# The third weight sum of an FFN unit made on GpSimd, and the first unit's products reordered

### What does this kernel compute?

```python
def swiglu(h, w_in, w_out):
    gu = h @ w_in
    gate, up = gu[..., :D_FF], gu[..., D_FF:]
    return (jax.nn.silu(gate) * up) @ w_out

x = x + 0.5 * swiglu(rms_norm(x, g[0]), ffn_w_in[l, 0], ffn_w_out[l, 0])
...
return rms_norm(x, final_norm)
```

### What does the change do?

Five things: (1) the third weight sum (S3) of every unit moves from VectorE to GpSimd, behind the fourth sum of the next unit. (2) In each FFN's first unit (number 2) the products run as 1, 2, 5, 6, 3 instead of 5, 1, 2, 6, 3; TensorE waits for the sums of the inputs only before product 5, and ScalarE takes the snapshots in the new order, the fifth's behind the second SiLU. (3) GpSimd's first sum of unit 3 waits for the split sums of the inputs and no longer for the split of the fourth pair. (4) In two stages ScalarE squares a tile before it makes the product input of it, instead of after. (5) The stores of the final result are all issued by SyncE; before, ScalarE issued every second one of the second half.

```diff
@@ products_of
+    if u == PLAIN:
+        return [(n, s, u) for n in (1, 2, 5, 6, 3)]
@@ sync
-            def store(q, k):
-
-                sp.wait_ge(s_fin, q * DT + k + 1)
-                sp.dma_start(out[k][:, HALVES[q]], X[:, k, HALVES[q]]).then_inc(s_out, 16)
-
-            for k in range(DT):
-                store(0, k)
-            for k in range(0, DT, 2):
-                store(1, k)
+            for q, side in enumerate(HALVES):
+                for k in range(DT):
+                    sp.wait_ge(s_fin, q * DT + k + 1)
+                    sp.dma_start(out[k][:, side], X[:, k, side]).then_inc(s_out, 16)
@@ gpsimd
+            def sum3(s, u):
+
+                loaded(s, u, S3)
+                tt(raw(s, u, S3), raw(s, u, S3), raw(s, u, S3, 0), ALU.add).then_inc(s_sum3, 1)
+
@@ gpsimd, unit_sums (first_units and second_units likewise)
                     pool.wait_ge(s_prod, DONE[3, s, u - 2])
                     sum4(s, u)
+                    sum3(s, u - 1)
+                sum3(s, last)
@@ gpsimd, first_units
-                pool.wait_ge(s_wlo, STEP["pair", s, 3])
+                pool.wait_ge(s_t_lo, 4 * s + 4)
                 sum1(s, 3)
@@ scalar, first_units
                 unit_g_hi(s, 0)
+                copy_first(s, 2)
+                unit_hi(s, 3, 3)
+                silu(s, 1)
                 copy_fifth(s, 2)
-                unit_hi(s, 3, 3)
-                copy_first(s, 2)
-                silu(s, 1)
                 unit_g_hi(s, 1)
@@ scalar, kv_and_product_input
+                square(N_KV, d)
                 if d < 4:
                     product_input(FFN1A, d)
-                square(N_KV, d)
@@ scalar, ahead of FFN1B
+                    square(N_IN1B, d - 1)
                     product_input(FFN1B, d - 1)
-                    square(N_IN1B, d - 1)
@@ scalar, end
-            for k in range(1, DT, 2):
-                act.wait_ge(s_fin, DT + k + 1)
-                act.dma_start(out[k][:, HALVES[1]], X[:, k, HALVES[1]]).then_inc(s_out, 16)
@@ vector
-            def sum3(s, u):
-
-                a = place(unit_slot(s, u, S3))
-                dve.wait_ge(s_ld[load_slot(("unit", s, u, S3))], LOADED["unit", s, u, S3])
-                tt(WR[:, a, 1, :], WR[:, a, 1, :], WR[:, a, 0, :], ALU.add).then_inc(s_sum3, 1)
-
@@ vector, units (first_units, last_unit and second_units likewise)
                     slots_lo("unit", s, u + 1, 2)
-                    sum3(s, u)
                     slots_lo("unit", s, u + 1, 3)
@@ tensor, unit
                 if u == PLAIN:
+                    unit_product(1, s, u)
+                    unit_product(2, s, u)
                     pe.wait_ge(s_t_lo, 4 * s + 4)
+                    unit_product(5, s, u)
+                    pe.wait_ge(s_snap, snap(s, u, FIRST))
+                    unit_product(6, s, u)
+                    pe.wait_ge(s_snap, snap(s, u, FIFTH))
+                    unit_product(3, s, u)
+                    return
```

More of the change, by code:

```diff
@@ L227, in snap @@
 def snap(s, u, n):
-    return 3 * units_before(s, u) + n + 1
+    return 3 * units_before(s, u) + ((FIRST, FIFTH, SIXTH).index(n) if u == PLAIN else n) + 1
 G_IN0A, G_S5, G_IN0B, G_KV, G_IN1A, G_DQ, G_IN1B, G_FIN = (8 * i for i in range(8))
@@ L1088, in first_units @@
                 sum4(s, 3)
+                sum3(s, 2)
                 for u in range(4, 11):
@@ L1094, in first_units @@
                     sum4(s, u)
+                    sum3(s, u - 1)
+                sum3(s, 10)
             def second_units(s):
@@ L1105, in second_units @@
                 sum4(s, 12)
+                sum3(s, 11)
                 unit_sums(s, 13, 21)
@@ L2109, in first_units @@
                 gate_scale(s, 0)
-                sum3(s, 2)
                 gate_up(s, 0)
@@ L2173, in second_units @@
                 slots_lo("unit", s, 12, 2)
-                sum3(s, 11)
                 slots_lo("unit", s, 12, 3)
@@ L2698, in unit_product @@
                     last = three(bank[:, HALVES[side]], WS[:, a, 0, j * P:(j + 1) * P], WS[:, a, 1, j * P:(j + 1) * P],
-                                 h8(False, s, j, 0, b), h8(False, s, j, 1, b), j == 0 and n in (1, 5))
+                                 h8(False, s, j, 0, b), h8(False, s, j, 1, b), j == 0 and n in ((1, 2) if u == PLAIN else (1, 5)))
                 last.then_inc(s_prod, 1)
```

### Where does the old version spend its time?

The page is one execution under the profiler, slowest core; times in us unless marked ns, Lnnn a source line. Parts: engine busy times, 40 slices in busy tenths (PEclk is TensorE's granted clock), DMA queues, the critical chain, the costliest instruction groups (busy, mean ns, idle before and its releaser), DMA issues.

```text
span 1731.8 us, 26778 instructions
## 1 busy us (share of the span) xinstructions
PE 1704.3 (98%) x10767; PEld 1498.8 (87%) x10767; DVE 1257.6 (73%) x1475; ACT 799.6 (46%) x1233; POOL 637.0 (37%) x456
## 2 busy tenths in 40 slices
PE   9999999997999999999999999999999999999998
PEld 6888877886889998999889989998877799889986
DVE  7877888648667874886778767875775878548853
ACT  6242333347435542454455533543575555325532
POOL 8997373016014635451225204521200345025401
PEclk9999999999999999999999999999999999999999
DMA  6365546599433643563345534652411335445541
GB/s 204 122 170 142 164 128 182 164 326 322 131 100 111 188 146 113 172 182 123 109 133 174 173 103 147 190 166 73 146 37 49 97 120 162 140 128 177 169 130 62
DMA packets 115787, 254.47 MB, mean 147 GB/s; under 512 B 25968, under 2 KB 36336, under 8 KB 114640
## 3 DMA queue, kind: packets, MB, share of 16 engines
q1 hardware_dynamic: 104032, 236.53, 43.9%
q0 software_dynamic: 2592, 13.51, 2.3%
q10 hardware_dynamic: 9040, 2.72, 0.6%
HBM read 229.65 MB, written 23.07 MB: 146 GB/s over the span
## 4 chain that ended last, share of the span: by engine, by line
PE 85%; DVE 7%; ACT 3%; issue 2%; DMA 2%; SPq 1%; POOL 0%; DVEq 0%; POOLq 0%; ACTq 0%
PE bank L2452 27%; PE bank L2453 27%; PE bank L2454 27%; PE bank L2912 1%; DMA w_slots_raw<-wunit 1%; DVE w_split L1766 1%; PE bank L2609 1%; DVE w_slots L2005 1%; PE bank L2891 1%; DVE g_split L1780 0%; DMA x_res<-xT 0%; SPq L617 0%; PE bank L2482 0%; PE bank L2904 0%; DVE h_products_raw L2034 0%
## 5 line engine op out<-in xcount | busy, mean ns | idle before, releaser
L2005 DVE TENSOR_TENSOR w_slots<-w_slots_raw,w_slots 128x1024 fp32r<-128x1024 f32 (+1 forms) x311 | 380.0, 1227 | 156.7 <-ACT w_slots L1392 110.4
L2452 PE MATMUL bank<-h_products,w_slots 128*128 128x256 f32 (+1 forms) x1720 | 491.5, 286 | 0.5 <-DVE w_slots L2005 0.2
L2453 PE MATMUL bank<-h_products,w_slots 128*128 128x256 f32 (+1 forms) x1720 | 491.0, 285 | 0.0
L2454 PE MATMUL bank<-h_products,w_slots 128*128 128x256 f32 (+1 forms) x1720 | 491.0, 285 | 0.0
L1392 ACT ACTIVATE w_slots<-w_slots_raw 128x1024 fp32r<-128x1024 f32 (+1 forms) x311 | 293.8, 968 | 245.0 <-DVE w_slots_raw L2012 129.5
L2452 PEld LDWEIGHTS bank<-h_products,w_slots 128*128 128x128 f32 x1720 | 329.9, 192 | 4.1 <-ACT fifth_product L1428 1.1
L2453 PEld LDWEIGHTS bank<-h_products,w_slots 128*128 128x128 f32 x1720 | 330.0, 192 | 2.2
L2454 PEld LDWEIGHTS bank<-h_products,w_slots 128*128 128x128 f32 x1720 | 330.0, 192 | 1.6
L1766 DVE TENSOR_TENSOR w_split<-w_raw,w_split 128x1024 fp32r<-128x1024 f32 x98 | 165.3, 1695 | 84.5 <-ACT w_split L1187 83.8
L1059 POOL TENSOR_TENSOR w_slots_raw<-w_slots_raw 128x512 f32<-128x512 f32 x60 | 103.9, 1731 | 311.1 <-DMA w_slots_raw<-wunit 288.1
L2452 PE MATMUL bank<-g_tiles,w_slots 128*128 128x512 f32 (+1 forms) x539 | 208.2, 386 | 0.0
(11 more groups left out here) (380 smaller groups left out, 2836.2 us busy)
## 6 DMA issues: line engine op xcount, KB each, us to landing
w_slots_raw<-wunit SPq DMA_DIRECT2D x180, 512.0 KB, 3.8
w_raw<-wstream SPq DMA_DIRECT2D x98, 512.0 KB, 3.9
w_slots_raw<-wout SPq DMA_DIRECT2D x66, 512.0 KB, 4.1
w_slots_raw<-wunit SPq DMA_DIRECT2D x60, 256.0 KB, 4.4
op_slot<-s_ops SPq DMA_DIRECT2D x5, 2048.0 KB, 11.0
s_ops<-ops_out SPq DMA_DIRECT2D x16, 512.0 KB, 3.1
op_slot<-s_ops POOLq DMA_DIRECT2D x3, 2048.0 KB, 13.8
s_ops<-c_pow POOLq DMA_DIRECT2D x8, 512.0 KB, 5.3
```

The costliest lines, as they stand in the source:

```text
L2005: tt(slots(False, key, 1), slots(True, key, 1), slots(False, key, 0).bitcast(F32), ALU.subtract).then_inc(s_wlo, 1)
L2452: mm(bank, hi, x_hi, start=start, stop=True, skip_group_check=True)
L2453: mm(bank, hi, x_lo, start=False, stop=True, skip_group_check=True)
L2454: return mm(bank, lo, x_hi, start=False, stop=True, skip_group_check=True)
```

### How fast was the old version?

| | |
|---|---|
| time, median of 3 runs | 1736.9 us (1733.56 to 1736.91) |
| profiled execution | 1733.56 us |
| its span | 1731.8 us |
| TensorE (PE) busy | 1704.3 us, 98% |
| VectorE (DVE) busy | 1257.6 us, 73% |
| ScalarE (ACT) busy | 799.6 us, 46% |
| GpSimd (POOL) busy | 637.0 us, 37% |

### What was expected?

TensorE was taken to bound the kernel where the change acts. Terms -0.3 +0.3 +0.5 +0.7 gave +1.2 us beside 1736.9 us; the likeliest time was named as 1737.8 us, range 1734.5 to 1740.8 us.

### Did it help?

New time over old: 1.0073, so slower.

The changed kernel takes 1748.4 us (median; 1745.2 to 1750.28) beside 1736.8 us: ratio 1.0073, 95% interval 1.0054 to 1.0091, so 9 to 16 us slower. The forecast was 1737.8 us, no change, in a range from 1734.5 to 1740.8 us.

A forecast was written before the change was run, and what follows sets the result against it.

The forecast's parts named there:

- the new order of the products: Third unit of three stages: TensorE has no gap at its start, so reordering buys nothing; 0.3 us cost in all.
- the later snapshot: Reordered unit: its second snapshot comes just in time, costing 0 to 0.2 us in each of three stages.
- Third sums, steady part: Units: GpSimd works about 7.9 of 10.1 us and keeps pace; TensorE was not waiting, so the gain is almost nothing.
- The feared way to a loss: Every unit: VectorE's splits stretch 0.5 us each until TensorE waits a tenth of a us per unit, 6 us, giving 1743 us.
- the gap of 0.11 us that was to be saved: Near 1585, the chain by the third sum ends in this TensorE gap; three such gaps, at most 0.3 us together.
- GpSimd's earlier start, ahead of the last FFN: GpSimd does four sums about 2.4 us earlier, slowing VectorE's pair splits towards 1.7 us: +0.7 us.
- Square before product input: Ahead of the last FFN: the square sum moves forward, a gain of 0.2 us.
- Stores: At the end: eight issues on one queue instead of four on each, 0.39 us an issue, end later: +0.7 us.

### Why was the prediction wrong?

**The main cause.** The kernel became 12 us slower, and half of that is the new order of the products in the first unit of each FFN (1, 2, 5, 6, 3 instead of 5, 1, 2, 6, 3). With that order put back and all else kept, the changed kernel went from 1748.4 to 1742.6 us; a second pair of kernels that differ in it alone, run on one chip, gave 5.9 us. The forecast had 0.3 us for it. It argued that TensorE does not wait for the sums of the inputs at that point, so that a new order buys nothing, and priced the later snapshot at up to 0.2 us per FFN. Both hold: the snapshot waits are 0.18, 0.19 and 0.15 us. The missed step is who else waits for the moved product. Product 5 is the only reader of a weight slot, and the load of unit 4's first blocks waits for it. As third product it let that load start 2.9 us later against the unit's start (4.5 instead of 1.6 us). GpSimd's sums of unit 4 then ended 13.2 instead of 11.3 us behind that start, and VectorE's split ran beside GpSimd's next work in 2.23 us instead of 1.23 us. With the order put back the split was as slow (2.24 us), but the sums were on time and TensorE did not wait. Behind it in VectorE's queue stood the 0.42 us addition that frees a bank, and TensorE waited 0.93, 0.94 and 0.58 us for it in the three FFNs and 0.72, 0.73 and 0.72 us a unit later. Each such gap costs some 0.2 us beyond the idle time shown, as the weight loads' idle time tells (1.14 us where the products' is 0.93 us). The six gaps add up to 4.6 us, the snapshots to 0.5 us; with 0.2 us more for each gap this gives an estimate of 6.3 us, beside the 5.8 and 5.9 us measured. The rest of the 12 us is, by the runs, 2.8 us for GpSimd's earlier start (with the squares ahead of FFN1A), 1.5 us for the squares ahead of the last FFN, and 1.4 us for the third sums and the stores together; the last three are each near the noise.

**Order and third sums together.** The new order alone in the kernel before cost 3.0 us; in the kernel with the third sums on GpSimd it cost 5.9 us. The two intervals overlap, but the traces go the same way: TensorE's waits for it are 2.5 us in the one and 5.1 us in the other. A late start and a longer queue on GpSimd meet on the same splits: the three behind the small addition took 5.89 us in the changed kernel, and the next gap followed.

**Third sums, steady part: right.** The forecast said that GpSimd keeps pace and TensorE sees nothing of it, since the middle units have room. In a middle unit TensorE stayed busy 10.00 of 10 us. With only the third sums on GpSimd and the stores on one queue left of the change, the kernel took 1737.0 us, ratio 1.0010 (1.0000 to 1.0020). The feared way to a loss, that VectorE's splits stretch until TensorE waits a tenth of a us in every unit, went half way: the splits took 440.3 instead of 380.0 us in all, 1.0 us more per unit on average, but no wait in every unit came of it. Wrong by a little: the gap of 0.11 us that was to be saved is gone in that kernel, but two of 0.43 us stand at the start of the second halves of FFNs.

**GpSimd's earlier start, ahead of the last FFN: mechanism right, size wrong.** The forecast had 0.7 us. GpSimd starts its sums of unit 3 some 2.3 us earlier, and its four sums (the third among them) now run beside all of VectorE's splits there: the two of the pairs take 3.44 instead of 2.35 us, the next three 6.23 instead of 5.14 us. The stretch from TensorE's restart to the spread of the norm (a product that copies the norm's factors to all partitions, and waits for VectorE's splits) went from 10.16 to 12.34 us in the kernel with the order and the squares put back: 2.2 us, of which the forecast counted a third. With the start put back as well (and the squares ahead of FFN1A) it was 10.15 us again, and the ratio fell from 1.0026 to 1.0010, though these two intervals just overlap.

**Square before product input: wrong sign.** The forecast gave it a gain of 0.2 us, because the sum of squares starts earlier. It had no term for the product input, which comes later for seven of the eight tiles. For these seven, VectorE stands waiting for the product input, 1.31 instead of 0.79 us each, ahead of the addition that makes the next tile of the residual. The last tile comes later and TensorE waits 2.70 instead of 1.35 us. Put back, this gave 1.5 us, which is not clear of noise; made alone in the kernel before, it cost 3.0 us, of which the traces show 1.3 us of wait and 0.6 us of clock.

**Clock.** The forecast had no term for it. Behind the wait of 2.70 us the granted clock was 0.50 for some 7 us. It would seem to cost 3.5 us but did not: with the slow splits the spread waits for VectorE anyway. From restart to spread it took 12.43 us with the clock down in the changed kernel, and 12.34 us at full clock in the kernel with order and squares put back; with the squares alone put back it took 12.33 us with the clock down for some 3.5 us. The Trainium skill, "TensorE: Matmul & The Clock Gate", Part 1, says that TensorE drops to 1.2 GHz when it has been idle; this trace agrees, with a granted clock of 0.50, half of 2.4 GHz, behind the wait. That the same code ahead of the last FFN, with waits of 1.35 and 1.21 us, saw the fall in one profiled execution and not in another is left unexplained.

**Stores: about right.** Forecast 0.7 us. All on one queue, the last store's issue ends 1.4 us behind VectorE's last result, where it was 0.4 us: 1.0 us. The forecast took 0.39 us for one issue; the last eight took 3.76 us, 0.47 us each. The stores were not put back apart.

**The sum.** The forecast's terms add up to 1.2 us over 1736.9 us, which is 1738.1 us, not the 1737.8 us that it named; nothing hangs on the difference.

**What does not belong to the change.** The profiled execution of the kernel before was its fastest, 1733.6 us beside a median of 1736.8. A TensorE wait of 1.3 us at 1240 to 1250 us, absent from it, stands in all eight other traces, also in those of the two kernels whose edits lie elsewhere. The difference of the two spans, 15.6 us, is therefore larger than the change's 12 us.

### What carries over to other kernels?

Before reordering the readers of a buffer, list everything that waits for each of them: the consumers, and also the load that refills the slot. The first reader moved to third place delays that load by two products, 2.9 us here, even where no engine was waiting for the reader's own operands. And an addition moved to GpSimd is not charged by its own length, but by what VectorE does beside it at the places where TensorE waits for VectorE: look at the start and the end of each stage, not at the middle.

### What did the runs show of the hardware?

- A VectorE split with both inputs in SBUF, 128x1024 float32, took 1.23 us alone and 2.23 us beside GpSimd additions; those took 1.30 us beside nothing of the kind and up to 2.3 us beside such splits, though one of 1.30 us stands beside the split of 2.23 us as well. With 60 additions of 0.69 us taken off VectorE and made by GpSimd, VectorE's busy time rose by 18 us. The Trainium skill, "SBUF — State Buffer", Who interferes with whom, says that a VectorE instruction with two SBUF inputs contends with a GpSimd instruction that reads SBUF; by that rule the traces agree.
- The granted clock fell to 0.50 behind a single TensorE wait of 2.66 us in a stretch otherwise full of work, and stayed there for some 3.5 us in that kernel and 7 us in the changed one (wait of 2.70 us). With waits of 1.35 and 1.21 us it fell in one kernel and stayed at 1.00 in another. Where VectorE sets the next step, as here, it cost 0.1 to 0.6 us up to that step.
